# Seven instead of five output-projection tiles in the last mixer iteration of a hybrid decoder layer

**Trace summary.** The page is one execution under the profiler, slowest core; times in us unless marked ns, Lnnn a source line. Parts: engine busy times, 40 slices in busy tenths (PEclk is TensorE's granted clock), DMA queues, the critical chain, the costliest instruction groups (busy, mean ns, idle before and its releaser), DMA issues.

```text
span 1226.2 us, 17486 instructions; the slowest of 8 cores (1215.7 to 1226.2 us)
## 1 busy us (share of the span) xinstructions
PE 1015.4 (83%) x5186; PEld 487.2 (40%) x5186; DVE 709.9 (58%) x1260; ACT 341.8 (28%) x584; POOL 315.7 (26%) x267
## 2 busy tenths in 40 slices
PE   3857776767865898777899999989999998998875
PEld 1433333323422444333334544534454463333431
DVE  0456667467652786667678434454443344778775
ACT  1423333435441556341112111101111111222231
POOL 5604443201313421103223400214004000233343
PEclk9978788889986999989899999999999999999998
DMA  9613535317441342317445710236004000133332
GB/s 287 226 22 138 155 134 135 98 34 150 139 120 69 102 141 69 88 42 214 129 129 150 215 66 1 81 126 186 22 1 159 1 5 13 42 89 90 91 91 90
DMA packets 94586, 126.93 MB, mean 104 GB/s; under 512 B 57632, under 2 KB 63136, under 8 KB 94496
## 3 DMA queue, kind: packets, MB, share of 16 engines
q1 hardware_dynamic: 40608, 112.45, 28.6%
q10 hardware_dynamic: 53888, 13.38, 6.4%
HBM read 94.61 MB, written 17.83 MB: 92 GB/s over the span
## 4 chain that ended last, share of the span: by engine, by line
PE 52%; DVE 19%; issue 10%; DMA 6%; ACT 6%; POOL 4%; ACTq 2%; DVEq 1%; SPq 0%; POOLq 0%
PE psb L1465 11%; PE psb L1474 11%; PE psb L1488 10%; PE psb L521 9%; PE psb L1442 3%; DVE st L1629 3%; POOL rs L1735 3%; DVE R L1676 2%; PE psb L579 2%; DVE R L1645 2%; PE psb L514 2%; DMA stage<-wu 2%; DVE Z L947 1%; ACT hb L1554 1%; PE psb L570 1%
## 5 line engine op out<-in xcount | busy, mean ns | idle before, releaser
L1465 PE MATMUL psb<-hT,wgs 128*128 128x512 bf16 (+2 forms) x880 | 184.7, 354 | 16.2 <-DMA hT<-hb 11.6
L1488 PE MATMUL psb<-wds,actb 128*128 128x512 bf16 x748 | 179.2, 379 | 5.4 <-DVE R L1676 5.2
L1474 PE MATMUL psb<-hT,wus 128*128 128x512 bf16 (+2 forms) x880 | 181.5, 350 | 0.0
L1665 DVE TENSOR_TENSOR actb<-sgt,psb 128x512 bf16<-128x512 f32 (+2 forms) x110 | 66.7, 607 | 196.2 <-PE psb L1474 181.4
L1578 ACT ACTIVATE sgt<-psb 128x512 f32<-128x512 f32 (+2 forms) x110 | 58.7, 534 | 371.3 <-PE psb L1465 358.1
L1676 DVE TENSOR_TENSOR R<-psb,R 128x512 f32<-128x512 f32 x204 | 136.9, 688 | 34.0 <-PE psb L1488 24.4
L521 PE MATMUL psb<-R,wA 128*128 128x512 bf16 x384 | 108.0, 437 | 45.8 <-ACT SG L710 22.4
L1465 PEld LDWEIGHTS psb<-hT,wgs 128*128 128x128 bf16 x880 | 86.5, 99 | 102.5 <-issue 23.8
L1474 PEld LDWEIGHTS psb<-hT,wus 128*128 128x128 bf16 x880 | 86.7, 99 | 77.9 <-issue 4.0
L1735 POOL TENSOR_TENSOR rs<-t2a,cm 128x1 f32<-128x1 f32 x34 | 45.5, 1339 | 269.4 <-DVE t2a L1634 252.5
L521 PE MATMUL psb<-R 128*128 128x512 bf16 x384 | 98.1, 403 | 12.4 <-DVE EB L1073 7.4
(11 more groups left out here) (155 smaller groups left out, 1298.7 us busy)
## 6 DMA issues: line engine op xcount, KB each, us to landing
stage<-wl SPq DMA_DIRECT2D x22, 512.0 KB, 5.8
stage<-wd SPq DMA_DIRECT2D x22, 512.0 KB, 4.7
stage<-wg SPq DMA_DIRECT2D x20, 512.0 KB, 4.6
stage<-wu SPq DMA_DIRECT2D x20, 512.0 KB, 5.2
xsl<-xp SPq DMA_DIRECT2D x16, 512.0 KB, 4.3
yp<-R SPq DMA_DIRECT2D x16, 512.0 KB, 3.0
stage<-xT SPq DMA_DIRECT2D x12, 512.0 KB, 7.0
R<-wl SPq DMA_DIRECT2D x10, 512.0 KB, 8.8
```

The lines of the kernel that those rows point to most:

```text
L1465: r = e.matmul(ps[B_G][:, 0:n], lhsT=wgs[G % 2][:, k, hs(c)], rhs=hT[:, k, t0:t0 + n], start=(k == 0), stop=(k == 7))
L1474: r = e.matmul(ps[bank][:, 0:n], lhsT=wus[G % 2][:, k, hs(c)], rhs=hT[:, k, t0:t0 + n], start=(k == 0), stop=(k == 7))
L1488: r = e.matmul(ps[B_D[q]][:], lhsT=actb[(G * NB + b) % 2][:, c, hs(t - BTILES[b][0])], rhs=wds[G % 2][:, c, half(q)], start=(c == 0), stop ...
L1665: e.tensor_tensor(out=actb[(G * NB + b) % 2][:, c, 0:n], in0=sgt[m % 2][:, 0:n], in1=ps[u_bank(G, m)][:, 0:n], op=ALU.mult).then_inc(s["ac ...
```

**Starting point.**

| | us |
|---|---|
| median of 3 runs | 1231.6 (1227.1 to 1232.17) |
| the profiled execution | 1228.67 |
| its slowest core, core 7, first to last instruction | 1226.2 |
| span of the other cores | 1215.7 to 1225.6 |

**Reference program.**

```python
def decoder_layer(x, p, pos, lb, s_a, s_b, ...):
    mix, s_a_new, s_b_new = token_mixer(x, pos, lb, s_a, s_b, ...)   # ends in concat([o_a, o_b]) @ w_out
    h = layer_norm(DN_ALPHA * x + mix, ln1_g, ln1_b)
    ffn = (jax.nn.silu(h @ w_ffn_gate) * (h @ w_ffn_up)) @ w_ffn_down
    h = layer_norm(DN_ALPHA * h + ffn, ln2_g, ln2_b)
    gate = jax.nn.sigmoid(h @ w_ple_gate + b_ple_gate)
    y = h + gate * (p.astype(h.dtype) @ w_ple_proj)
```

**Modification.**

`BESIDE` gets two more slots, 14 and 15, for tiles 5 and 6. A new constant `K0` = 7 takes the place of the written-out 5 (and `K0 - 1` that of 4) everywhere in group 0: in unit u, PE, DVE and SP now take tile u + 7 instead of u + 5, and `norm`, `root`, `copy_down` and `turn` take tile u + 6 instead of u + 4. Tiles 5 and 6 use banks 1 and 2, so the first up product waits for `r1` = 14, the residual of tile 6. No instruction is added or taken away.

```diff
-        BESIDE = [1, 3, 6, 8, 11]
+        BESIDE = [1, 3, 6, 8, 11, 14, 15]
+        K0 = len(BESIDE)
...
-            for t in range(2, 5):
+            for t in range(2, K0):
                 x_load(e, t)
...
-                if u + 5 < NT:
-                    x_load(e, u + 5)
+                if u + K0 < NT:
+                    x_load(e, u + K0)
...
-            banks = (1, 2) if t < 5 else B_W
+            banks = (1, 2) if t < K0 else B_W
...
-            if t == 5:
+            if t == K0:
                 e.wait_ge(s["mix"], MIXED)
...
-                    e.wait_ge(s["r1"], 10)
+                    e.wait_ge(s["r1"], 2 * K0)
...
-                    if u + 5 < NT:
-                        wout(e, u + 5)
+                    if u + K0 < NT:
+                        wout(e, u + K0)
...
-                if u + 4 < NT:
-                    copy_down(e, u + 4)
-                    turn(e, u + 4)
+                if u + K0 - 1 < NT:
+                    copy_down(e, u + K0 - 1)
+                    turn(e, u + K0 - 1)
...
-                if u + 4 < NT:
-                    norm(e, u + 4)
+                if u + K0 - 1 < NT:
+                    norm(e, u + K0 - 1)
...
-                if u + 5 < NT:
-                    residual(e, u + 5)
-                    stats(e, u + 5)
+                if u + K0 < NT:
+                    residual(e, u + K0)
+                    stats(e, u + K0)
...
-            for t in range(4):
+            for t in range(K0 - 1):
                 root(t)
...
-                if u + 4 < NT:
-                    root(u + 4)
+                if u + K0 - 1 < NT:
+                    root(u + K0 - 1)
```

More of the change, by code:

```diff
@@ L1617, in residual @@
                     e.wait_ge(s["d_x%d" % (t % 2)], 16 * (t // 2 + 1))
-                e.scalar_tensor_tensor(out=R[:, t, half(q)], in0=xsl[t % 2][:, half(q)], scalar=float(ALPHA), in1=ps[((1, 2) if t < 5 else B_W)[q]][:],
+                e.scalar_tensor_tensor(out=R[:, t, half(q)], in0=xsl[t % 2][:, half(q)], scalar=float(ALPHA), in1=ps[((1, 2) if t < K0 else B_W)[q]][:],
                                        op0=ALU.mult, op1=ALU.add).then_inc(s["r1"], 1)
```

**Effect.** The kernel now needs 1.1% less time.

| | before | changed |
|---|---|---|
| median, us | 1230.63 (4 runs, 1227.1 to 1232.17) | 1217.57 (4 runs, 1215.09 to 1219.14) |
| ratio | | 0.9886 (95% interval 0.9852 to 0.992) |
| profiled execution, us | 1228.67 | 1217.23 |
| slowest core's span, us | 1226.2 | 1214.9 |

The changed kernel is 13.1 us faster by the medians, 11.3 us by the two profiled spans. The slowest core is still core 7. Ratios in this document are of fast executions alone: in some, whatever the kernel, the cores of one die show a lower granted clock and take up to a tenth longer, which leaves 3 of 8 for the kernel with all parts together (e11).

The account below looks back on a forecast made before the run. DVE was taken to set the pace in block 0, 7.45 us a unit, stalling PE. Unit 14 starting at 659.4 plus 0.4 instead of 672.86 gives 13.1 us: 1231.6 - 13.1 = 1218.5 us, range 1212.5 to 1225.5.

Parts of the forecast that it names:

- The DVE chain: DVE on core 7: head 3 done at 556.6, norm 7 starting at 569.8 not 576.56, norm 16 at 643.9 not 665.80.
- residual 7: DVE's residual of tile 7, delayed by the slow `wout(7)`; 0.4 us added to the start of unit 14.
- PE's arrival at block 1: PE ready for block 1 at 586.7 us at full clock, 588.4 with the clock loss.
- PE's new idle times: PE in unit 0: 1.2 us idle, then 2.7 before the up product, plus 1.7 us for lower clock.
- The cost, the later end of the mixer: Head 3 at 556.6 instead of 551.1, so `MIXED` 5.5 us later; `x_load(7)` still lands in time.
- rival 1: Load of tile 7's rows is late, DVE waits 3.6 us: gain 9.5, 1222.1 us; chance 0.10.
- The stalls before blocks 1 and 2: PE's 9.16 us and 2.40 us waits for transposes, with the half-rate stretches behind them, vanish.
- The end of the group: DVE is the later engine; unit 14 starts at 659.4 plus 0.4 us, before at 672.86.
- the wait of `down(7)`: Near 648 us PE's `down(7)` waits about 1 to 2 us for DVE's first half of `add_down(6)`.
- The gain is carried to the end: From 672.86 us on PE works through, so the 13.1 us gain reaches the end undiminished.
- the length of the transpose: Tile 7's transpose, issued at 574.8, takes 5.17 us and lands at 580.0, or 585.2 if doubled, ahead of PE.
- rival 2: DVE is faster than thought and PE alone decides: gain 15.3, 1216.3 us; chance 0.09.

Follow-up runs that it names:

- e11: Changed kernel (seven tiles) plus unit 0's up product in bank 7, group 1's weights four units later, and casts before roots: ratio 0.9833 to the kernel before, stretch 128.9 us.

**Why the prediction was right, and where it was not.**

Forecast 1218.5 us, measured 1217.57; forecast gain 13.1, measured 13.1 by the medians. That the two agree to the tenth is luck: the stretch gives 12.9 on core 7 and 12.0 as the median of the cores, the profiled spans 11.3. Point by point, on core 7:

- *The DVE chain*: head 3 done at 556.6 (measured: the next instruction starts at 556.96), norm 7 at 569.8 (570.67), norm 16 at 643.9 (644.51). The mixer of this execution ends 0.34 us later, which is in each number. The largest miss is the 1.0 us that residual 7 waited for the slow projection, where I had counted 0.4. The terms that I listed for PE's arrival at block 1 add up to 586.3 at full clock, not 586.7, and 1216.3 less 3.5 is 1212.8, not 1212.5; neither changes the result.
- *PE's new idle times*: 1.2 and 2.7 us forecast, 1.22 and 2.64 measured; lower clock behind the second, 1.7 us forecast, 1.6 measured (3.49 instead of 1.89). That they cost nothing but the delay of residual 7 was shown by the run with bank 7. The 1.7 came from core 7, one of only two cores of the kernel before (3 and 7) on which the clock fell behind the 2.4 us wait; in the changed kernel it fell on five of eight, core 7 among them. That it did was luck.
- *The cost, the later end of the mixer*: none forecast, none of 1.5 us or more found by moving head 3 back. The load of tile 7's rows, which rival 1 held against it, took at most 5.7 us on core 7 and 7.5 on core 3, of the 9.5 that it had, and on no core did DVE wait for such rows.
- *The stalls before blocks 1 and 2*: gone, with their half-rate stretches.
- *The end of the group*: unit 14 at 659.8 forecast, 660.32 measured, 12.5 us before the 672.86 of the earlier trace rows. The term that was mis-sized is the wait of `down(7)`: 0.46 us, not 1 to 2, as PE came later than I had it: behind the half-rate stretch it reached unit 10 at 640.35, the later of my two figures. On core 6, where the clock did not fall, the wait is 1.23.
- *The gain is carried to the end*: 532.7 and 532.4 us after the stretch.

**The step that failed** is the length of the transpose. I took the 5.17 us that the transpose of tile 7 took on core 7 as given, and was content that twice that, 10.3, would still land before PE asked. In the changed kernel it took 4.9 to 5.3 us on cores 1, 2, 4, 5 and 7, but 10.5, 11.5 and 9.8 on cores 0, 3 and 6, which are also the cores whose clock had not fallen, so that PE came 1.7 us earlier. On core 7 it landed 7.8 us before PE began block 1, on core 3 0.8 us before. Core 3, this transpose alone:

```profile
DMA to landing us min/median/max: 11.5/11.5/11.5
```

With bank 7, where PE comes earlier still, cores 3 and 6 wait 0.9 and 0.8 us. So the lead of two units is enough, but barely so on some cores, and I had checked it by a doubled number without knowing what sets it. What sets it is the other traffic: with the weights later in the changed kernel it is 4.7 to 6.0 us on all cores.

The account of why tile 7 was late in the kernel before, DVE's pace and the 3.61 us for tile 5's rows, stands on core 7 and five more. It leaves out about 3 us on cores 4 and 5, and it does not tell what a faster DVE would bring: with the early load norm 7 started 2.5 to 4.2 us sooner, and on seven cores the way from there to block 1 was 2.5 to 5.2 us longer.

A second error stands in the rivals: rival 2's 15.3 us for PE alone left the half-rate stretch out.

**What to carry to other kernels.**

When an engine waits for a chain of several engines and a DMA, giving it work that is ready anyway can help more than speeding up one link, since the lead covers whichever link is the late one. Here two projections of finished tiles brought 12.0 us, a faster DVE alone nothing, and a faster DVE with other transfers moved away 5.7. Measure the lead against the longest transfer on every core, not on one. Before speeding up a link, look at the time from issue to landing of the DMA at its end: where it spread from 3 to 16 us here, moving other transfers out of that time was the cure. Compare such variants over the stretch that they change, core by core, and not by the whole execution, whose scatter hides 1 us.

**What the runs showed of the hardware that was not expected.**

The same idle time does not always cost the same clock. In one execution of the changed kernel PE waited 2.64 or 2.65 us before the up product of unit 0 on all eight cores; the 8 matmuls behind it took 1.89 us on cores 0, 3 and 6, 2.48 on cores 1, 4 and 5, and 3.43 and 3.49 on cores 2 and 7. Core 0 beside core 1:

```profile
558.74 1.89 PE L1475 MATMUL psb<-hT,wus 128*128 128x512 bf16 x8 [2.65 <-DVE R L1619]
```

```profile
560.75 2.48 PE L1475 MATMUL psb<-hT,wus 128*128 128x512 bf16 x8 [2.65 <-DVE R L1619]
```

In the run with the later weights, where PE waits for nothing at the end of the group, this alone splits the cores into 130.8 us (0, 1, 3 and 6) and 132.5 (2, 4, 5 and 7). The kernel before had it too: behind the wait of 2.37 to 2.40 us before block 2 the 8 matmuls took 1.89 us on six cores and 3.37 and 3.49 on cores 3 and 7.

The root on POOL, a power of 128 numbers, took 0.55 us where DVE was in no norm pass and 1.39 where a pass ran beside it, which is what the second pass of the norm then waits 0.59 us for in nearly every unit:

```profile
555.60 0.55 POOL L1736 TENSOR_TENSOR rs<-t2a,cm 128x1 f32<-128x1 f32 x1 [7.91 <-DVE t2a L1635]
562.99 1.39 POOL L1736 TENSOR_TENSOR rs<-t2a,cm 128x1 f32<-128x1 f32 x1 [6.84 <-DVE t2a L1635]
```

Over the eight cores of this execution 232 roots began beside a norm pass of DVE; they took 1.4 to 1.5 us, and each ended 0.4 us after the pass. The 40 others took 0.5 to 0.6 us. That POOL stands until the pass ends is read from these times; no run took the pass away from beside the root.
